# Joining two experts' rows by diagonal matrices on TensorE, with eight gather places

### What does this kernel compute?

```python
def layer_norm(x, g, b):
    xf = x.astype(jnp.float32)
    mu = jnp.mean(xf, -1, keepdims=True)
    var = jnp.mean(jnp.square(xf - mu), -1, keepdims=True)
    return ((xf - mu) * lax.rsqrt(var + LN_EPS)).astype(x.dtype) * g + b
...
def hier_moe(h, w_rg, b_rg, w_re, b_re, w_gate, w_up, w_down):
    ...
    top_logits, top_idx = lax.top_k(e_in_group, TOP_K_IN_GROUP)       # two experts of each token
    top_w = jax.nn.softmax(top_logits, -1) * g_prob[..., None]        # their weights
    ...
    for e in range(N_EXPERTS):
        hid = jax.nn.silu(h @ w_gate[e]) * (h @ w_up[e])
        y = y + gates[..., e:e + 1] * (hid @ w_down[e])
    return y
...
        x = layer_norm(ALPHA * x + ffn, ln2_g[l], ln2_b[l])           # ALPHA = 2 ** 0.25
```

### What does the change do?

For every tile and expert ScalarE writes a diagonal matrix, the identity with each row scaled by that token's weight. TensorE multiplies the gathered rows by it and adds the two experts up in PSUM, in plain float32 (two halves of 512 columns, four matmuls a tile), after 30 transposes of the identity at the start. VectorE then makes ALPHA times the residual plus that sum in one operation, in place of two after a scaling on ScalarE. `part` has eight places in place of four; a gather waits for the matmuls that read its place, and no longer for gain and shift. GpSimd issues all 16 gathers first and then adds the shift of tiles 0, 1, 2, 4 and 5; VectorE adds that of tiles 3, 6 and 7.

```diff
--- before.py
+++ after.py
@@ -245,6 +245,12 @@
             halfway()
         last = nc.tensor.matmul(out, left, right, start=(n == 0), stop=(n == len(terms) - 1))
     return last
+
+
+def keep_busy(nc, out, ident, turns):
+
+    for _ in range(turns):
+        nc.tensor.transpose(out, ident[:, :], ident[:, :])
 
 
 def rotate(book, ps, turner, cos, sin, raw, chunks, parts=P):
@@ -2367,25 +2373,37 @@
                 steps(dve, step)
 
 
-def combine_norm(book, A, slots, weights, rows, gain, shift, stats, after):
+def combine_norm(book, ps, A, ident, slots, weights, rows, gain, shift, stats, after):
+
 
     nc = book.nc
-    with ExitStack() as ctx, Stage(book, "scaled", "added", "consts_in", "moments", "roots", "inverses", "dve_steps",
-                                   "gained", "divided", "shifted", "stored") as (
-            block, scaled, added, consts_in, moments, roots, inverses, steps, gained, divided, shifted, stored):
-        part = ctx.enter_context(nc.sbuf_tensor("part", [P, 4, D], F32))
+    PLACES, BANKS, BY_DVE = 8, 4, (3, 6, 7)
+    with ExitStack() as ctx, Stage(book, "diagonal_ready", "mixed_full", "summed", "gain_in", "shift_in", "moments",
+                                   "roots", "inverses", "dve_steps", "gained", "divided", "shifted", "shifted_dve",
+                                   "stored") as (
+            block, diagonal_ready, mixed_full, summed, gain_in, shift_in, moments, roots, inverses, steps, gained,
+            divided, shifted, shifted_dve, stored):
+        part = ctx.enter_context(nc.sbuf_tensor("part", [P, PLACES, D], F32))
+        diagonal = ctx.enter_context(nc.sbuf_tensor("diagonal", [P, 2 * T, P], F32))
         bn = ctx.enter_context(nc.sbuf_tensor("bn_combine", [P, T, 2, 6], F32))
         mv = ctx.enter_context(nc.sbuf_tensor("mv_combine", [P, T, 2], F32))
         var, root = stats[:, 0, 0:T], stats[:, 1, 0:T]
         (gain, gain_from), (shift, shift_from) = gain, shift
         came_in = A["came_in"]
+        by_pool = [t for t in range(T) if t not in BY_DVE]
+
+        def bank(t):
+            return ps[:, 2 * (t % BANKS):2 * (t % BANKS) + 2, :].rearrange("p a b -> p (a b)")
 
         @block.sync
         def _(sp):
-            sp.dma_start(gain[:, :], gain_from).then_inc(consts_in, 16)
-            sp.dma_start(shift[:, :], shift_from).then_inc(consts_in, 16)
+            sp.dma_start(gain[:, :], gain_from).then_inc(gain_in, 16)
+            sp.dma_start(shift[:, :], shift_from).then_inc(shift_in, 16)
             for t in range(T):
-                sp.wait_ge(shifted, t + 1)
+                if t in BY_DVE:
+                    sp.wait_ge(shifted_dve, BY_DVE.index(t) + 1)
+                else:
+                    sp.wait_ge(shifted, by_pool.index(t) + 1)
                 sp.dma_start(after[:, t, :], rows[:, t, :]).then_inc(stored, 16)
 
             sp.wait_ge(stored, 16 * T)
@@ -2396,17 +2414,14 @@
                 pool.wait_ge(divided, t + 1)
                 nc.gpsimd.tensor_tensor(rows[:, t, :], rows[:, t, :], shift[:, :], ALU.add).then_inc(shifted, 1)
 
-            pool.wait_ge(consts_in, 32)
             for n in range(2 * T):
-
-                if n >= 4:
-                    pool.wait_ge(added, n - 3)
-                pool.indirect_dma_start(part[:, n % 4, :], None, A["expert_out"],
+                if n >= PLACES:
+                    pool.wait_ge(mixed_full, (n - PLACES) // 2 + 1)
+                pool.indirect_dma_start(part[:, n % PLACES, :], None, A["expert_out"],
                                         bass.IndirectOffsetOnAxis(ap=slots[:, n % 2, n // 2:n // 2 + 1], axis=0))\
-                    .then_inc(came_in[n % 4], 16)
-                if n % 2 and n >= 7:
-                    add_shift(n // 2 - 3)
-            for t in range(T - 3, T):
+                    .then_inc(came_in[n % PLACES], 16)
+            pool.wait_ge(shift_in, 16)
+            for t in by_pool:
                 add_shift(t)
 
         @block.scalar
@@ -2417,8 +2432,9 @@
                 nc.scalar.activation(rows[:, t, :], rows[:, t, :], ACT.Copy, scale=root[:, t:t + 1])\
                     .then_inc(divided, 1)
 
-            for t in range(T):
-                nc.scalar.activation(rows[:, t, :], rows[:, t, :], ACT.Copy, scale=ALPHA).then_inc(scaled, 1)
+            for n in range(2 * T):
+                nc.scalar.activation(diagonal[:, n, :], ident[:, :], ACT.Copy,
+                                     scale=weights[:, n % 2, n // 2:n // 2 + 1]).then_inc(diagonal_ready, 1)
             for t in range(T):
                 act.wait_ge(moments, t + 1)
                 nc.scalar.activation(root[:, t:t + 1], var[:, t:t + 1], ACT.Sqrt).then_inc(roots, 1)
@@ -2426,16 +2442,28 @@
                     divide(t - 1)
             divide(T - 1)
 
+        @block.tensor
+        def _(pe):
+            keep_busy(nc, ps[:, 7, 0:P], ident, 30)
+            for t in range(T):
+                if t >= BANKS:
+                    pe.wait_ge(summed, t - BANKS + 1)
+                for n in (2 * t, 2 * t + 1):
+                    pe.wait_ge(diagonal_ready, n + 1)
+                    pe.wait_ge(came_in[n % PLACES], 16 * (n // PLACES + 1))
+                    for c in range(2):
+                        last = nc.tensor.matmul(bank(t)[:, tile(c, HALF)], diagonal[:, n, :],
+                                                part[:, n % PLACES, tile(c, HALF)], start=(n % 2 == 0),
+                                                stop=(n % 2 == 1))
+                last.then_inc(mixed_full, 1)
+
         @block.vector
         def _(dve):
             chain = Chain(dve, steps)
 
-            def gather_added(n):
-                dve.wait_ge(came_in[n % 4], 16 * (n // 4 + 1))
-                out = rows[:, n // 2, :]
-                nc.vector.scalar_tensor_tensor(out=out, in0=part[:, n % 4, :], scalar=weights[:, n % 2, n // 2:n // 2 + 1],
-                                               in1=out, op0=ALU.mult, op1=ALU.add).then_inc(added, 1)
-                dve.wait_ge(added, n + 1)
+            def add_shift(t):
+                dve.wait_ge(divided, t + 1)
+                nc.vector.tensor_tensor(rows[:, t, :], rows[:, t, :], shift[:, :], ALU.add).then_inc(shifted_dve, 1)
 
             def norm(t):
                 one = slice(t, t + 1)
@@ -2444,19 +2472,26 @@
                 nc.vector.scalar_tensor_tensor(out=rows[:, t, :], in0=rows[:, t, :], scalar=mv[:, t, 0:1],
                                                in1=gain[:, :], op0=ALU.subtract, op1=ALU.mult).then_inc(gained, 1)
 
-            dve.wait_ge(consts_in, 32)
             for t in range(T):
-                dve.wait_ge(scaled, t + 1)
-                gather_added(2 * t)
-                gather_added(2 * t + 1)
+                dve.wait_ge(mixed_full, t + 1)
+                nc.vector.scalar_tensor_tensor(out=rows[:, t, :], in0=rows[:, t, :], scalar=ALPHA, in1=bank(t),
+                                               op0=ALU.mult, op1=ALU.add).then_inc(summed, 1)
+                dve.wait_ge(summed, t + 1)
                 for c in range(2):
                     ins = nc.vector.bn_stats(bn[:, t, c, :], rows[:, t, tile(c, HALF)])
                 chain.step(ins)
                 chain.step(nc.vector.bn_aggr(mv[:, t, :], bn[:, t, :, :]))
                 nc.vector.tensor_scalar(var[:, t:t + 1], mv[:, t, 1:2], LN_EPS, None, ALU.add).then_inc(moments, 1)
+                if t == 1:
+                    dve.wait_ge(gain_in, 16)
                 if t >= 1:
                     norm(t - 1)
+                if t == 5:
+                    dve.wait_ge(shift_in, 16)
+                    add_shift(3)
             norm(T - 1)
+            add_shift(6)
+            add_shift(7)
 
 
 def project_two(book, ps, A, layer, ident, high, low, qk, rows_out, scratch, band, sink, stats, meanwhile):
@@ -3400,7 +3435,7 @@
             experts_one(book, ps, A, ident, block_tokens, block_expert, block_slot, expert_ends, raw_experts)
         gain = sb(mid, "ln2_gain", [P, D])
         shift = sb(mid, "ln2_shift", [P, D])
-        combine_norm(book, A, slots, weights, rows, (gain, A["ln2_g"].broadcast_to([P, D])),
+        combine_norm(book, ps, A, ident, slots, weights, rows, (gain, A["ln2_g"].broadcast_to([P, D])),
                      (shift, A["ln2_b"].broadcast_to([P, D])), stats, A["residual_rows"])
 
 
@@ -3574,7 +3609,7 @@
 
         A["taken_one"] = [ctx.enter_context(nc.semaphore(f"taken_one{n}")) for n in range(2)]
         A["raw_in"] = [ctx.enter_context(nc.semaphore(f"raw_in{n}")) for n in range(RAW_SLOTS)]
-        A["came_in"] = [ctx.enter_context(nc.semaphore(f"came_in{n}")) for n in range(4)]
+        A["came_in"] = [ctx.enter_context(nc.semaphore(f"came_in{n}")) for n in range(8)]
         A["residual"] = nc.dram_tensor("residual", (S, D), F32).ap()
         A["normed"] = nc.dram_tensor("normed", (S, D), F32).ap()
         A["expert_out"] = nc.dram_tensor("expert_out", (BLOCKS * P, D), F32).ap()
```

### Where does the old version spend its time?

One profiled execution on the slowest core, in us unless ns is written; L12 is line 12 of the kernel. 1 busy time (PEld: TensorE's weight loads), 2 busy tenths in 40 slices (PEclk: granted clock), 3 DMA queues, 4 the chain that ended last, 5 costly groups with the idle time before them and its releaser, 6 DMA issues. The chain is left out here.

```text
span 3968.3 us, 53782 instructions
## 1 busy us (share of the span) xinstructions
PE 3447.9 (87%) x18166; PEld 2552.0 (64%) x18166; DVE 2631.8 (66%) x4360; ACT 2054.9 (52%) x3310; POOL 389.7 (10%) x302
## 2 busy tenths in 40 slices
PE   7995798779946998999599999789989995999996
PEld 3442466667735865567478888669555674888884
DVE  1696664578864246565589999641655645999996
ACT  0571363168843245444277777531554442777774
POOL 0001300012231000100011111110000000111110
PEclk9997889889978999999799999989999996999998
DMA  2100002277543110002399999631100024999997
GB/s 89 65 1 11 7 1 97 83 293 264 202 158 128 49 29 23 27 1 81 134 344 382 393 384 382 255 120 33 29 22 27 1 105 163 362 382 382 382 389 275
DMA packets 122204, 650.36 MB, mean 164 GB/s; under 512 B 14112, under 2 KB 22688, under 8 KB 70048
## 3 DMA queue, kind: packets, MB, share of 16 engines
q1 hardware_dynamic: 101568, 573.48, 37.2%
q0 software_dynamic: 15984, 58.20, 5.1%
q10 hardware_dynamic: 4464, 16.25, 1.0%
HBM read 585.50 MB, written 62.39 MB: 163 GB/s over the span
## 5 line engine op out<-in xcount | busy, mean ns | idle before, releaser
L3226 DVE TENSOR_TENSOR low_ring<-mix,high_ring 128x2048 fp32r<-128x2048 f32 x256 | 576.9, 2285 | 41.3 <-ACT high_ring L3175 41.3
L3175 ACT ACTIVATE high_ring<-mix 128x2048 fp32r<-128x2048 f32 x256 | 477.8, 1937 | 80.3 <-PEq L125 80.3
L3116 PE MATMUL ps<-high_ring,x_high 128*128 128x512 f32 x1024 | 410.1, 400 | 14.7 <-DVE low_ring L3226 7.4
L3118 PE MATMUL ps<-high_ring,x_low 128*128 128x512 f32 x1024 | 401.1, 392 | 0.0
L3117 PE MATMUL ps<-low_ring,x_high 128*128 128x512 f32 x1024 | 400.6, 391 | 0.0
L3226 DVE TENSOR_TENSOR low_ring<-more_raw,high_ring 128x2048 fp32r<-128x2048 f32 x128 | 290.3, 2287 | 27.9 <-ACT high_ring L3175 27.9
L3175 ACT ACTIVATE high_ring<-more_raw 128x2048 fp32r<-128x2048 f32 x128 | 247.0, 1930 | 0.0
L3116 PEld LDWEIGHTS ps<-high_ring,x_high 128*128 128x128 f32 x1024 | 193.2, 189 | 78.3 <-DVE low_ring L3226 20.2
L3118 PEld LDWEIGHTS ps<-high_ring,x_low 128*128 128x128 f32 x1024 | 193.1, 189 | 41.5
L3117 PEld LDWEIGHTS ps<-low_ring,x_high 128*128 128x128 f32 x1024 | 193.3, 189 | 38.0
L3116 PE MATMUL ps<-high_ring,h_high 128*128 128x512 f32 x512 | 205.2, 401 | 0.0
(11 more groups left out here) (487 smaller groups left out, 8035.4 us busy)
## 6 DMA issues: line engine op xcount, KB each, us to landing
mix<-in_expert_units SPq DMA_DIRECT2D x256, 1024.0 KB, 7.9
more_raw<-in_expert_units SPq DMA_DIRECT2D x128, 1024.0 KB, 8.8
raw_experts<-in_expert_units SPq DMA_DIRECT2D x16, 3072.0 KB, 11.5
expert_out<-out ACTq DMA_DIRECT2D x31, 512.0 KB, 2.7
mix<-in_w_turned SPq DMA_DIRECT2D x20, 512.0 KB, 3.7
feats<-residual SPq DMA_DIRECT2D x16, 512.0 KB, 7.1
qk_tail<-in_w_out SPq DMA_DIRECT2D x8, 1024.0 KB, 8.3
mix<-residual SPq DMA_DIRECT2D x16, 512.0 KB, 3.3
```

The source lines that it names most:

```text
L3116: nc.tensor.matmul(ps[:, bank, :], left_high, high, start=first, stop=False)
L3118: return nc.tensor.matmul(ps[:, bank, :], left_low, high, start=False, stop=final)
L3175: nc.scalar.activation(w_high[:, n % RING, :], raw[n % RAW_UNITS], ACT.Copy).then_inc(high_ready, 1)
L3226: nc.vector.tensor_tensor(w_low[:, n % RING, :], raw[n % RAW_UNITS], w_high[:, n % RING, :].bitcast(F32), ALU.subtract).then_inc(low_ready, 1)
```

### How fast was the old version?

| what | before |
|---|---|
| time, median of 3 | 3970.08 us |
| time of the profiled execution | 3970.15 us |
| its span | 3968.3 us |
| mean granted TensorE clock | 0.928 |
| PE busy | 3447.9 us, 87% |
| DVE busy | 2631.8 us, 66% |
| ACT busy | 2054.9 us, 52% |
| POOL busy | 389.7 us, 10% |

### What happened to the run time?

New time over old: 0.998, so close to no change.

The changed kernel takes 3962.9 us (median of 20 executions), the kernel before 3969.5 us (also 20): a ratio of 0.998, 95% interval 0.9973 to 0.9986. It is faster by 6.6 us, where 14.2 us were forecast. One of the 20 executions of the changed kernel took 6836 us, at a granted clock of 0.87; the ratio is that of the others.

A forecast was written before the change was run, and what follows sets the result against it. The prediction took the stage to be bound by VectorE and summed start 4.3 + middle 9.1 - 1.25 for a shift on VectorE + end 2.1 = 14.2 us off 3970.1, so 3956 us, range 3950 to 3963.

The forecast's parts named there:

- the band given 0.27: Whole kernel: the outcome that the time stays within 0.3% of the kernel before, chance 0.27.
- the middle: First tile summed to VectorE's last gain product: seven tiles lose one sum, 9.1 us, less 1.25 for a shift add.
- the end: From VectorE's last gain product to the last shift: two shifts on VectorE cut 4.7 us to about 2.6, 2.1 won.
- the start: Until VectorE has summed the first tile: gathers begin near 1139.1 without the wait, first tile summed by 1149.3, 4.3 us won.
- a microsecond or two either way: VectorE's operations in the stage: GpSimd's shift adds may stretch them by that much; not counted in the sum.
- The way to the other side: TensorE at half clock between bursts: 7 us a tile, stage about 6 us later, 3976 us; chance of slower 0.03.

### Why the direction and the range were right, and the sum twice too large

The kernel became 6.6 us faster (3969.5 to 3962.9 us); the forecast was 3956 us, 14 us faster, in a range of 3950 to 3963. That the range holds the result, by 0.1 us, is luck, as single executions lie further apart; and of the three outcomes the one given 0.70, faster by over 0.3%, did not come: 0.2% lies in the band given 0.27. The direction came right because the middle and the end carried it; the start gave nothing.

**Main cause.** VectorE bounds this stage (busy 42.9 of 44 us from 1153 to 1197 in the kernel before), and the change takes one of its two weighted sums a tile away (1.28 us each, eight tiles) by letting TensorE weight and add the gathered rows. The middle of the stage fell from 43.3 to 37.4 us. With those sums put back on VectorE, and the early gathers, the eight gather places and the divided shift adds kept, the kernel took 3975.3 us (ratio to before 0.9997 to 1.0017): together they bring nothing by themselves, as what they win at the start and the end VectorE loses in the middle. But TensorE's part brings nothing by itself either: with four places, gathers that wait for gain and shift, and all of GpSimd's adds between the gathers, the kernel took 3979.7 us (1.0009 to 1.0028), since TensorE then waits for gathers, 17.7 us in all, and VectorE for TensorE. The gain is that of the sum; early gathers, eight places and GpSimd's order together let it through, and the share of each is not known.

**The start: 4.3 us forecast, 0.1 us measured. This is the step that failed.** The prediction took from the trace before that the second gather is in use 6.7 us after the first is issued, and kept that figure for gathers issued 6 us earlier, which put its use at 1145.8 us of the span. It was in use at 1149.45, 9.8 us after the first issue: about 3.7 of the 4.3 us are lost there. These gathers share the DMA engines with 1 MB of gain and shift, which the kernel before had landed first: the wait that the change takes away had also kept the two apart. With the early gathers the second expert's rows were used 8.6 us after their issue, in place of 5.5 us before. With the two loads issued only after the second gather had landed, it took at most 5.2 us, and the start fell from 14.6 to 11.1 us. TensorE did not idle in that kernel either, but with 50 transposes in place of 30 it did not idle beside the loads, and the start still took 14.3 us: about 3 us of the fall are due to the loads. The Trainium skill says the same of the sharing (DMA: Bandwidth & Descriptors, section "Issuing engines are not separate DMA queues"): transfers started by ScalarE, SyncE or GpSimd run on the same 16 DMA engines and interleave. The traces agree: from 1145 to 1149 us, while the shift was still on its way (8.3 us from issue to landing, 4.8 us in the kernel before), the DMA share was 1.03 and the rate 420 GB/s; the kernel before, with its first gathers alone, moved 248 GB/s from 1147 to 1149 us. TensorE's clock came on top: it idled 2.0 us after its transposes, and its first tile took 5.4 us and not 3.5. This alone was worth little: in the kernel with 50 transposes the first expert's half took 1.9 us, and it then waited for the second gather, so that the time stayed at 3962.9 us; the half clock had cost at most the 0.9 us by which the second expert's half was slower. The early start was still of use: without it, with the gathers waiting again, the start was 3.8 us longer and the time 3966.1 us. It pays for the way through TensorE. The working had slips as well: 30 transposes at 0.24 us from 1139 on end at 1146 and not near 1145, and with 3.5 us of TensorE and 1.3 of VectorE the first tile is summed at 1150.9, 2.7 us sooner than before and not 4.3. That the transposes ended at 1145.0 all the same, in 6.0 us and not 7.1, was luck.

**The middle: 7.9 us forecast (9.1 less 1.25 for one shift add on VectorE), 5.9 us measured.** The sums went as forecast, from 2.59 to 1.21 us a tile. What was mis-sized is GpSimd's effect on VectorE, for which the prediction allowed "a microsecond or two either way". With the adds moved behind all gathers, two of them run back to back, and a VectorE operation that reads two operands in SBUF stands until they end: 3.80 us for a gain product of 1.26, and 1.88 us for two others. With GpSimd's adds left out (five tiles then lack their shift) the middle fell from 37.4 to 33.7 us and the time to 3958.8 us. The kernel before had lost 1.7 us this way (11.8 us for eight gain products against 10.1), so the change adds 2.1 us, where the sum had none. The Trainium skill names the mechanism (SBUF — State Buffer, section "SBUF: two separate sides"): VectorE and GpSimd share one pair of ports as an exclusive lock, and a VectorE operation with two SBUF inputs blocks against a GpSimd operation that reads SBUF. The trace agrees: the sum that reads one operand from PSUM and the moments kept their length under GpSimd's adds.

**The end: 2.1 us forecast, 2.1 us measured** (7.8 to 5.7 us), by two shift adds on VectorE in place of GpSimd's.

**From stage to kernel.** The stage is 8.1 us shorter, the span 6.6 us. The 1.5 us between are not explained. The table loads of later stages run 7.9 to 6.5 us ahead of before, without a step at any one place, and one profile each can't separate that from scatter.

**The way to the other side** was that TensorE stays at half clock for all tiles. It did not: from 1151 us to its last matmul near 1176 the granted clock was 1.00, and VectorE waited for it only at the first two tiles, 0.46 us at the second.

### What carries over to other kernels?

Before an early start is counted, ask what the removed wait kept apart: a transfer's time from issue to use holds only for the traffic it was read in. When work is taken from VectorE to TensorE, the added step lies in the latency of the first tile; here eight gather places and a GpSimd that issued all gathers before its adds, together, kept it off the rest. Place GpSimd's adds where VectorE is not about to read two operands in SBUF; back to back they block it until the last one ends.

### What did the runs show of the hardware?

- A gather of 128 rows of 4 KB is in use 4.5 to 4.6 us after its issue when it is the first and no load runs beside it. With two broadcast loads of 512 KB beside them the first took 6.7 to 7.7 us and the second 8.0 to 9.1 us, in four kernels.
- The blocking between VectorE and GpSimd goes both ways. GpSimd's issue of one gather took 0.94 us alone and up to 1.86 us beside VectorE's sums with two SBUF operands; over 16 gathers 19.3 us before and 15.4 us after. A GpSimd add that ran 2.35 us took 3.40 us beside them.
- After 2.0 us of idling TensorE began at full clock, ran about four instructions at half and came back to full; in the stretch from 1145 to 1150 us the granted clock was 0.76. After 1.0 us of idling, in the kernel without GpSimd's adds, it did not drop (0.98 from 1142 to 1146 us).
